# Modulation rounds of four chunks, one per column group, and an earlier eviction in the mLSTM

## The chip, the cores and the metric

The kernel runs on one core of a Trainium2 chip. The metric is the device time of one execution in microseconds (us). Engines are TensorE (PE; its weight loads are PEld), VectorE (DVE), ScalarE (ACT), GpSimd (POOL) and SyncE (SP). Each engine works through its own queue in order, and the engines meet only at semaphores. DMAs are issued by SP and ACT, in the order of their queues.

## The reference

Two layers of a diffusion transformer block over 512 latent tokens and 256 context tokens, 1024 features, all in float32. Each layer is a mixer and a SwiGLU feed-forward network (FFN). Layer 0 mixes by neighbourhood attention beside a convolution module, layer 1 by a chunkwise mLSTM in both directions. Ahead of each norm and behind each mixer or FFN stands a modulation by the condition vectors `c` (latent) and `c_ctx` (context):

```
s_lat, s_ctx = silu(c), silu(c_ctx)
for l in range(DEPTH):
    mod_lat = s_lat @ ada_w[l] + ada_b[l]      # 6 x 1024 values: shift, scale, gate, twice
    mod_ctx = s_ctx @ ada_w[l] + ada_b[l]
    h = rms_norm(x, g) * (1 + scale) + shift   # x and ctx, each with its own
    x = x + gate1 * mixer(h)
    x = x + gate2 * swiglu(modulate(x, ...))
```

`ada_w` has 2 x 1024 x 6144 entries, 48 MB: the two condition vectors are multiplied by it once, and nothing else uses it. In the mLSTM the queries and keys pass a short convolution (5 taps), a SiLU with bias and a rotary embedding (rope); values, output gate and input and forget gates come from the same projection.

## The kernel before

Activations lie feature-major: a tile holds 128 features by 768 tokens (512 latent, 256 context). A weight tile is a *row* of 128x1024 in `w`. SP loads it into one of two buffers `raw`; ACT copies it to `w_hi` in a rounded format (`split_hi`, line 556), DVE writes the rest to `w_lo` (`split_lo`, line 561), and TensorE makes three products, hi x hi, hi x lo and lo x hi (`product`, line 590; `ab_product`, line 2243; `ml_product`, line 2431; `block`, line 2120; `first_pair`, line 2086). The order of the work is written out by hand in each engine's program; there is no planner.

**Modulation chunks.** 96 chunks of `ada_w`, each 128x1024 (512 KB), give 128 modulation values each for both condition vectors. `ada_row` (line 2095) multiplies one chunk: eight float32 matmuls, one per 128 input features k, with the two vectors (padded to 32 columns, `sT`) as weights and 128 columns of the chunk moving. A matmul of 32 weight columns writes one of four groups of 32 PSUM partitions; matmul k goes to group k % 4, so that the eight partial products of a chunk lie in four groups, two added up in each. Chunk q of a round takes PSUM columns 128q to 128q + 127. ACT copies the round's columns to SBUF, and `ada_sums` (line 2102) adds up the groups and turns the result by one matmul per chunk: the copied 128x128 rows as weights, the two-column constant `fold` (ones at the partitions 0, 32, 64, 96 and 1, 33, 65, 97) moving. DVE adds the bias and writes `mod`. In the trace a float32 matmul is two records.

Chunks 0 to 15 are done at the start, in four rounds of four (copies at line 896, 128x512), each followed by two features' worth of the first two projections. Chunks 16 to 47 go through 16 rounds of two beside the attention; they stay as they are. Chunks 48 to 95, layer 1's, go through 16 rounds of three beside the down products of layer 0's FFN.

**Layer 0's FFN** has four groups of hidden features, 6, 6, 6 and 4 tiles. In each, pairs of gate and up tiles are computed (seven half products each, `block`, with sums in `p1s`, `u2s`, `u3s`, `u4s` of `scr`), and then eight down products o = 0 to 7 (`product`), whose results DVE adds to X (`residual`, line 1349). Behind even o stands a round's rows, behind odd o its sums. ACT issues a round's three loads (`ada_next`, line 762; buffers are both halves of `adaw`, which hold pair weights at other times, and `slot4_raw` in `scr`): those of a group's first round ahead of `second_half_silu` of its last pair, the others at o = 2, 4 and 6, behind the copy of the round before (`ada_copy`, line 767). In the last group ACT's queue also holds, at the end of each o, the square of the updated block of X (`x_updated`, line 699), for the next norm.

**Start of the mLSTM.** Products are counted from 0: 0 and 1 are queries and keys of the first head pair, 2 and 3 its values, 4 and on the next pair's. Products 2 to 15 all use the PSUM columns `G[0]`, so each waits until its predecessor is evicted (`ml_out`, lines 1134 to 1143). `short_conv` (line 1836) runs on DVE between the steps of the gates' prefix sums; `silus` (lines 1148 to 1150) waits for it, then loads the other activation table back. ACT's queue there: `ml_out(0)`, `ml_split(3)`, `ml_out(1)`, `silus(0)`, `ml_out(2)`, `ml_split(4)`, an Exp, `v_augmented(0, 0)` (line 1158), `ml_out(3)`. TensorE's: product 2 in parts between small gate matmuls, then product 3 in three parts with the rotation (`rotate`, line 2444) and the value transposes (line 2459) between them, key transposes (line 2470), product 4.

Of the kernel before, what the change touches and what calls it, by code (L numbers as in the profile page):

```python
# [147 lines left out]
def program(nc, A, out):  # L148
# [3 lines left out]
    with ctx:  # L152
# [81 lines left out]
        adaf = (adaw[:, 0], adaw[:, 1], slot4_raw)  # L234
# [33 lines left out]
        adr_0 = scr[:, 8192:9216].rearrange("p (a n) -> p a n", a=2)  # L268
# [99 lines left out]
        s_adf = [sem(f"ada_ffn{i}_loaded") for i in range(3)]  # L368
# [251 lines left out]
        ADQ = PSf[:, 5 * 512:5 * 512 + 6]  # L620
# [65 lines left out]
        def _(act):  # L686
# [34 lines left out]
            def ffn_first():  # L721
# [36 lines left out]
                def ada_next(r):  # L758

                    act.wait_ge(s_adm, 48 + 3 * r)  # L760
                    for i in range(3):
                        act.dma_start(adaf[i], A["ada"][48 + 3 * r + i]).then_inc(s_adf[i], 16)

                def ada_copy(r):

                    act.wait_ge(s_adm, 51 + 3 * r)
                    nc.scalar.activation(adr_f, PS[:, 4, 0:384], ACT.Copy).then_inc(s_adr, 1)
# [14 lines left out]
                for g, (f0, nf) in enumerate(GROUPS):  # L782
# [25 lines left out]
                    ada_next(4 * g)  # L808
                    second_half_silu(q)
                    pair_hi(q, q + 2 - f0)  # L810
# [5 lines left out]
                    for o in range(8):  # L816
                        if o and o % 2 == 0:
                            ada_next(4 * g + o // 2)
                        if g == 3 and o == 4:
                            act.wait_ge(s_gw, 32)  # L820
                            nc.scalar.activation(wg_hi.rearrange("p k n -> p (k n)"), wg_raw, ACT.Copy).then_inc(s_wgh, 1)
                        if o < 7 or g == 3:
                            split_hi(act, (R + o + 1) // 2, (R + o + 1) % 2)
                        else:
                            block_hi(act, q + 1, 0)
                            block_hi(act, q + 1, 1)
                        if o % 2:
                            ada_copy(4 * g + o // 2)
# [36 lines left out]
            def out_proj(layer):  # L865
# [11 lines left out]
                act.wait_ge(s_mod, (20, 36)[layer])  # L877
# [237 lines left out]
            act.wait_ge(s_mod, 23)  # L1115
# [179 lines left out]
        def _(dve):  # L1295
# [56 lines left out]
            def ffn_first():  # L1352
# [48 lines left out]
                def sums(q):  # L1401
# [3 lines left out]
                    dve.wait_ge(s_u4, q)  # L1405
                    V.tensor_tensor(u2s, partial(2), p1s, ALU.add).then_inc(s_u2, 1)
# [46 lines left out]
                def ada_mods(r):  # L1453
                    a = 48 + 3 * r
                    dve.wait_ge(s_ads, 21 + r)
                    b = small[:, SM["ada_b"][0]:SM["ada_b"][1]]
                    V.tensor_tensor(mod[:, a:a + 3], ADQ.rearrange("p (a s) -> p a s", s=2),
                                    b[:, a:a + 3, None].to_broadcast([128, 3, 2]), ALU.add).then_inc(s_mod, 1)
# [27 lines left out]
                for g, (f0, nf) in enumerate(GROUPS):  # L1486
# [38 lines left out]
                    for o in range(8):  # L1525
# [9 lines left out]
                        if g == 3:  # L1535
                            if o == 0:
                                dve.wait_ge(s_mod, 26)
# [7 lines left out]
                        if o % 2:  # L1545
                            ada_mods(4 * g + o // 2)
# [258 lines left out]
            dve.wait_ge(s_mod, 36)  # L1805
# [180 lines left out]
            short_conv(0, 1)  # L1986
            dve.wait_ge(s_g1, 6)
# [71 lines left out]
        def _(pe):  # L2059
# [39 lines left out]
            def ada_sums(adr, dst, nq=4):  # L2099

                for q in range(nq):
                    last = MM(dst[:, 2 * q:2 * q + 2], adr[:, 128 * q:128 * q + 128], cn("fold"), start=True, stop=True)  # L2102
                last.then_inc(s_ads, 1)

            def block(q, b):
# [7 lines left out]
                if g and b == 4:  # L2113
                    pe.wait_ge(s_mod, 20 + 4 * g)
# [8 lines left out]
            def ffn_first():  # L2123
# [6 lines left out]
                for g, (f0, nf) in enumerate(GROUPS):  # L2130
# [85 lines left out]
            for n in range(4):  # L2216
# [3 lines left out]
                for q in range(4):  # L2220
                    ada_row(ada_w0[n][:, q], 6 + n % 2, q)
# [5 lines left out]
                ada_sums(adr_0[:, n % 2], ADP[n])  # L2227
# [91 lines left out]
            for U in range(NU):  # L2319
# [33 lines left out]
                if 1 <= U <= ADA_R:  # L2353
                    pe.wait_ge(s_adr, 4 + U)
                    ada_sums(adr_m, ADM, 2)
# [50 lines left out]
            pe.wait_ge(s_mod, 36)  # L2406
# [292 lines left out]
```

## Time and profile before

| | |
|---|---|
| median of 3 runs | 1760.2 us (1758.24 to 1762.16) |
| profiled execution | 1756.63 us, span 1754.8 us, mean granted clock 0.982 |
| TensorE busy | 1662.7 us (95%) |
| VectorE, ScalarE, GpSimd busy | 1022.2, 668.8, 77.3 us |
| DMA | 177.86 MB, mean 101 GB/s |

The span is the time from the first to the last instruction of the profiled execution. A busy TensorE is one with a matmul in flight, not one at its peak. The granted clock is TensorE's, as a share of its full 2.4 GHz; 0.50 is 1.2 GHz. In rows, `PS` is PSUM; `<-ACT c_early L1143` says that the instruction waited until ScalarE's instruction at line 1143, which writes `c_early`, had ended. Stages by time: the start to 55 us, projections and attention to 364, output projection to 439, layer 0's FFN to 1009 (its down products at 545 to 605, 692 to 753, 840 to 900 and 962 to 1007), the mLSTM to 1318, layer 1's FFN from 1374.

### The profile page before, as it was taken

Reading aid. Unit: us, or ns where it says so; the run is one execution under the profiler, and the core shown is the slowest. Engines: PE = TensorE matmul, PEld = TensorE weight load, DVE = VectorE, ACT = ScalarE, POOL = GpSimd, SP = SyncE. Lnnn points to the kernel's source line nnn. Section 1 sums busy time; section 2 is a strip of 40 time slices with the busy share of each in tenths; the row PEclk is TensorE's granted clock in tenths of the full one; section 3 lists DMA queues with packets and bytes.
Section 4 is the critical chain, followed back from the end, with each engine's and each line's share of the span. In section 5 each row is a group of like instructions: output and inputs, shape, how many; then the busy total and the mean of one; then the engine's idle time right before and its main releaser. Section 6 shows DMA issues by size and latency. Waiting matters only on the chain.

```text
span 1754.8 us, 26390 instructions
## 1 busy us (share of the span) xinstructions
PE 1662.7 (95%) x10284; PEld 1406.8 (80%) x10284; DVE 1022.2 (58%) x1586; ACT 668.8 (38%) x1185; POOL 77.3 (4%) x118
## 2 busy tenths in 40 slices
PE   5999999889899999999999987999998899999997
PEld 4888877678699899899899766777776688888885
DVE  5787777434895487378457554766544534343434
ACT  4344444442542144134224332545563422222322
POOL 0321011000200000000000000000000000000000
PEclk9999999899999999999999988999999999999999
DMA  8713333111114323422432521111113233233333
GB/s 338 97 61 109 124 118 128 49 65 60 61 49 155 134 73 110 179 73 73 180 109 100 204 73 37 49 37 37 40 58 120 72 97 121 97 116 105 110 108 132
DMA packets 49558, 177.86 MB, mean 101 GB/s; under 512 B 5553, under 2 KB 5809, under 8 KB 49329
## 3 DMA queue, kind: packets, MB, share of 16 engines
q1 hardware_dynamic: 33712, 123.86, 21.2%
q10 hardware_dynamic: 14976, 51.52, 8.0%
q0 software_dynamic: 768, 1.08, 0.9%
q8 instruction: 70, 1.15, 0.3%
q14 instruction: 32, 0.25, 0.1%
HBM read 172.21 MB, written 4.19 MB: 101 GB/s over the span
## 4 chain that ended last, share of the span: by engine, by line
PE 86%; DVE 6%; ACT 4%; DMA 3%; issue 1%; SPq 0%; POOL 0%; ACTq 0%; DVEq 0%
PE PS L590 34%; PE PS L2120 16%; PE PS L2243 9%; PE PS L2431 7%; PE PS L2095 3%; PE PS L2286 2%; DMA scr<-in_ada 2%; PE PS L2086 2%; PE PS L2302 1%; PE PS L2519 1%; PE PS L2518 1%; PE PS L2102 1%; PE PS L2386 1%; PE PS L2182 1%; PE PS L2268 1%
## 5 line engine op out<-in xcount | busy, mean ns | idle before, releaser
L561 DVE TENSOR_TENSOR w_lo<-raw,w_hi 128x1024 fp32r<-128x1024 f32 x172 | 211.5, 1230 | 120.7 <-ACT w_hi L556 114.4
L556 ACT ACTIVATE w_hi<-raw 128x1024 fp32r<-128x1024 f32 x172 | 181.2, 1054 | 231.2 <-PE PS L590 180.9
L590 PE MATMUL PS<-c_hi,w_hi 128*128 128x512 f32 (+1 forms) x672 | 207.2, 363 | 6.7 <-DVE w_lo L561 5.6
L1349 DVE SCALAR_TENSOR_TENSOR X<-PS,mod,X 128x512 f32<-128x512 f32 (+1 forms) x120 | 75.7, 659 | 222.8 <-PE PS L590 206.4
L590 PE MATMUL PS<-c_lo,w_hi 128*128 128x512 f32 (+1 forms) x672 | 203.4, 357 | 0.0
L590 PE MATMUL PS<-c_hi,w_lo 128*128 128x512 f32 (+1 forms) x672 | 203.3, 357 | 0.0
L590 PE MATMUL PS<-h_hi,w_hi 128*128 128x512 f32 x368 | 139.2, 385 | 4.4 <-DVE w_lo L561 4.4
L590 PE MATMUL PS<-h_hi,w_lo 128*128 128x512 f32 x368 | 138.9, 384 | 0.0
L590 PE MATMUL PS<-h_lo,w_hi 128*128 128x512 f32 x368 | 138.8, 384 | 0.0
L590 PEld LDWEIGHTS PS<-c_hi,w_hi 128*128 128x128 f32 x672 | 111.2, 189 | 31.0 <-DVE w_lo L561 8.8
L1654 DVE SCALAR_TENSOR_TENSOR c_early<-X,small,c_early 128x798 f32<-128x798 f32 x120 | 126.0, 1050 | 2.9
L590 PEld LDWEIGHTS PS<-c_lo,w_hi 128*128 128x128 f32 x672 | 111.1, 189 | 18.9
L590 PEld LDWEIGHTS PS<-c_hi,w_lo 128*128 128x128 f32 x672 | 110.9, 189 | 19.2
L2120 PE MATMUL PS<-h_hi,w_hi 128*128 128x384 f32 x320 | 107.3, 335 | 0.0
L2120 PE MATMUL PS<-h_hi,w_lo 128*128 128x384 f32 x320 | 107.0, 334 | 0.0
L2120 PE MATMUL PS<-h_lo,w_hi 128*128 128x384 f32 x320 | 107.0, 334 | 0.0
L2431 PE MATMUL PS<-h_hi,w_hi 128*128 128x512 f32 (+1 forms) x264 | 85.5, 378 | 12.8 <-ACT c_early L1143 9.4
L590 PEld LDWEIGHTS PS<-h_hi,w_hi 128*128 128x128 f32 x368 | 67.9, 188 | 19.2 <-DVE w_lo L561 5.5
L2431 PE MATMUL PS<-h_hi,w_lo 128*128 128x512 f32 (+1 forms) x264 | 80.9, 361 | 0.0
L2431 PE MATMUL PS<-h_lo,w_hi 128*128 128x512 f32 (+1 forms) x264 | 80.6, 360 | 0.0
L590 PEld LDWEIGHTS PS<-h_lo,w_hi 128*128 128x128 f32 x368 | 67.9, 188 | 13.7
L590 PEld LDWEIGHTS PS<-h_hi,w_lo 128*128 128x128 f32 x368 | 67.9, 188 | 13.7
(346 smaller groups left out, 3099.1 us busy)
## 6 DMA issues: line engine op xcount, KB each, us to landing
raw<-in_w SPq DMA_DIRECT2D x192, 512.0 KB, 3.4
adaw<-in_ada ACTq DMA_DIRECT2D x64, 512.0 KB, 4.2
adaw<-in_w SPq DMA_DIRECT2D x20, 512.0 KB, 4.1
scr<-in_ada ACTq DMA_DIRECT2D x16, 512.0 KB, 6.7
scr<-in_ada SPq DMA_DIRECT2D x4, 1024.0 KB, 14.7
c_early<-in_ada SPq DMA_DIRECT2D x4, 1024.0 KB, 19.3
X<-in_xT SPq DMA_DIRECT2D x4, 768.0 KB, 6.8
X<-in_xT ACTq DMA_DIRECT2D x1, 3072.0 KB, 10.4
```

What stands on the lines that cost most here:

```text
L556: nc.scalar.activation(w_hi[:, j], raw[:, j].rearrange("p (k n) -> p k n", k=KT), ACT.Copy).then_inc(s_hi, 1)
L561: nc.vector.tensor_tensor(w_lo[:, j], raw[:, j].rearrange("p (k n) -> p k n", k=KT), w_hi[:, j].bitcast(f32), ALU.subtract).then_inc(s_lo, 1)
L590: last = nc.tensor.matmul(G[j][:, a:b], w[:, j, k], m[:, k, a:b], start=(n == 1), stop=(n == 3 * k_tiles))
L1349: i = V.scalar_tensor_tensor(out=xs, in0=G[j][:, a:b], scalar=gv, in1=xs, op0=ALU.mult, op1=ALU.add)
L1654: V.scalar_tensor_tensor(out=y, in0=src, scalar=w, in1=y, op0=ALU.mult, op1=ALU.add)\
L2086: last = MM(G[j][:, a:b], x[:, j, k], m[:, k, a:b], start=(k == 0 and n == 0), stop=(k == KT - 1 and n == 2))
L2095: last = MM(PS[g:g + 32, bank, 128 * q:128 * q + 128], sT[:, k], w[:, 128 * k:128 * k + 128], start=(k < 4), stop=(k >= 4))
L2102: last = MM(dst[:, 2 * q:2 * q + 2], adr[:, 128 * q:128 * q + 128], cn("fold"), start=True, stop=True)
L2120: last = MM(partial(b), x[:, k], m[:, k], start=(k == 0 and n == 0), stop=(k == 3 and n == 2))
L2243: last = MM(dst[:, a:b], w[:, p % 2, k], m[:, k, a:b], start=(k == 0 and n == 0), stop=(k == KT - 1 and n == 2))
L2286: last = MM(PS[0:size, 6 + h, 128 * n:128 * n + 128], Pb[:, U % 2, h, c:c + size], dg[:, U % 2, h], start=True, stop=True)
L2431: last = MM(dst[:, a:b], w[:, i % 2, k], m[:, k, a:b], start=(k == 0 and n == 0), stop=(k == KT - 1 and n == 2))
```

## The change

Rounds of four chunks everywhere but in the attention. `ada_four` does a round's 32 matmuls ordered by k, chunk q in column group q, so that each group holds one chunk, summed over all eight k, in the same 128 PSUM columns. The copy is then 128x128, and `ada_turned` turns all four chunks by one matmul, with two columns of each 32 of the identity moving. The FFN's 48 chunks go through 12 rounds at o = 0, 2 and 4 of each group; o = 6 has none. The fourth buffer lies on `u2s`, `u3s` and part of `u4s`; so the fourth load of a group's first round is issued behind `second_half_silu`, and DVE's `sums` of the next group wait for the last round's rows. In the mLSTM, ACT evicts product 2 and splits weight tile 4 ahead of the SiLUs, and product 3 and weight tile 5 ahead of the first value copy; DVE splits tiles 4 and 5 earlier to match, and TensorE runs products 3 and 4 whole.

```diff
-        adaf = (adaw[:, 0], adaw[:, 1], slot4_raw)
+        adaf = (adaw[:, 0], adaw[:, 1], slot4_raw, scr[:, 5 * HALF:5 * HALF + 1024])
...
-                def ada_next(r):
+                def ada_next(r, i0=0, i1=4):
-                    act.wait_ge(s_adm, 48 + 3 * r)
-                    for i in range(3):
-                        act.dma_start(adaf[i], A["ada"][48 + 3 * r + i]).then_inc(s_adf[i], 16)
+                    act.wait_ge(s_adm, 48 + 4 * r)
+                    for i in range(i0, i1):
+                        act.dma_start(adaf[i], A["ada"][48 + 4 * r + i]).then_inc(s_adf[i], 16)
...
-                    ada_next(4 * g)
+                    ada_next(3 * g, 0, 3)
                     second_half_silu(q)
+                    ada_next(3 * g, 3, 4)
                     pair_hi(q, q + 2 - f0)
...
-                        if o and o % 2 == 0:
-                            ada_next(4 * g + o // 2)
+                        if o in (2, 4):
+                            ada_next(3 * g + o // 2)
...
-                nc.scalar.activation(adr_0[:, n % 2], PS[:, 6 + n % 2], ACT.Copy).then_inc(s_adr, 1)
+                nc.scalar.activation(adr_0[:, n % 2], PS[:, 6 + n % 2, 0:128], ACT.Copy).then_inc(s_adr, 1)
...                                                  # ScalarE, mLSTM
             ml_out(1)
-            silus(0)
             ml_out(2)
             ml_split(4)
+            silus(0)
             act.wait_ge(s_g2, 18)
...
-            v_augmented(0, 0)
             ml_out(3)
             ml_split(5)
+            v_augmented(0, 0)
...                                                  # VectorE
+                    if q in FIRST[1:]:
+                        dve.wait_ge(s_adm, 48 + 12 * FIRST.index(q))
                     V.tensor_tensor(u2s, partial(2), p1s, ALU.add).then_inc(s_u2, 1)
...
             short_conv(0, 1)
+            ml_split(4)
             dve.wait_ge(s_g1, 6)
...
             rope(0)
-            ml_split(4)
             dve.wait_ge(s_g3, 4)
             decays(0)
+            ml_split(5)
             keys_weighted(0)
-            ml_split(5)
...                                                  # TensorE
+            def ada_four(ws, bank):
+                for k in range(KT):
+                    for q, w in enumerate(ws):
+                        last = MM(PS[32 * q:32 * q + 32, bank, 0:128], sT[:, k], w[:, 128 * k:128 * k + 128],
+                                  start=(k == 0), stop=(k == KT - 1))
+                last.then_inc(s_adm, 4)
+
+            def ada_turned(adr, dst):
+                pick = ident.rearrange("p (g r) -> p g r", g=4)[:, :, 0:2]
+                MM(dst.rearrange("p (g s) -> p g s", g=4), adr, pick, start=True, stop=True).then_inc(s_ads, 1)
...
-                        r = 4 * g + o // 2
-                        if o % 2 == 0:
+                        r = 3 * g + o // 2
+                        if o in (0, 2, 4):
                             pe.wait_ge(s_adr, 20 + r)
-                            for i in range(3):
+                            for i in range(4):
                                 pe.wait_ge(s_adf[i], 16 * r + 16)
-                                ada_row(adaf[i], 4, i)
-                        else:
+                            ada_four(adaf, 4)
+                        elif o in (1, 3, 5):
                             pe.wait_ge(s_adr, 21 + r)
                             pe.wait_ge(s_mod, 20 + r)
-                            ada_sums(adr_f, ADQ, 3)
+                            ada_turned(adr_f[:, 0:128], ADQ)
...
-                for q in range(4):
-                    ada_row(ada_w0[n][:, q], 6 + n % 2, q)
+                ada_four([ada_w0[n][:, q] for q in range(4)], 6 + n % 2)
...
-            ml_product(3, 0, 2)
+            ml_product(3)
             rotate(0)
-            ml_product(3, 2, 4)
             transpose_values(0, 0)
-            ml_product(3, 4, 8)
+            ml_product(4)
             transpose_keys(0)
-            ml_product(4)
             transpose_values(0, 1)
             ml_product(5, 0, 4)
```

The other lines fit counts to 12 rounds of four (waits for `s_mod` 36 become 32, and so on).

## Rows read from the trace of the kernel before

**Rows 1.** The page's chain that ended last, by engine (share of the span).
```profile
PE 86%; DVE 6%; ACT 4%; DMA 3%; issue 1%; SPq 0%; POOL 0%; ACTq 0%; DVEq 0%
```
**Rows 2.** Who TensorE waited for, whole span: us in total, times, longest us.
```profile
PE PS L2431 <- ACT c_early L1143: 9.4, 4, 8.1
...
PE PS L2095 <- DMA scr<-in_ada: 4.2, 4, 2.4
```
**Rows 3.** TensorE in order of time, mLSTM: start, us, line, out<-in, count [idle before].
```profile
1065.42 0.98 PE L2431 MATMUL PS<-h_hi,w_hi 128*128 128x512 f32 x2 [8.11 <-ACT c_early L1143]
...
1079.38 0.47 PE L2431 MATMUL PS<-h_hi,w_hi 128*128 128x512 f32 x1 [0.34 <-ACT c_early L1143]
...
1084.95 0.82 PE L2459 MATMUL PS<-const,c_early 128*128 128x128 f32 x6
1087.25 0.59 PE L2431 MATMUL PS<-h_hi,w_hi 128*128 128x512 f32 x2 [1.48 <-ACT c_early L1134]
```
**Rows 4.** ScalarE in order of time, start of the mLSTM.
```profile
1061.60 0.72 ACT L1148 ACTIVATE c_early<-c_early,small 128x512 f32<-128x512 f32 x1 [12.62 <-DVE c_early L1836]
...
1064.46 0.81 ACT L1143 ACTIVATE c_early<-PS 128x768 f32<-128x768 f32 x1
```
**Rows 5.** Chain in order of time, first FFN group: start us, us, what.
```profile
551.25 1.45 PE PS L2095 x48
...
559.25 0.56 PE PS L2102 x6
559.81 6.47 PE PS L590 x36
```
**Rows 6.** Stretches after TensorE's idle: us, engines' busy us, PEclk, DMA share, GB/s.
```profile
25.10:28.60 3.50, 3.50 (x64) 3.10 (x64) 3.50 (x5) 1.53 (x4) 0.00 (x0) 0.51 1.04 426
...
1065.40:1069.60 4.20, 4.18 (x13) 3.62 (x14) 0.00 (x0) 1.15 (x2) 0.00 (x0) 0.50 0.00 0
...
1340.10:1344.00 3.90, 3.90 (x17) 3.24 (x18) 2.50 (x3) 1.58 (x2) 0.00 (x0) 1.00 0.59 134
1379.80:1383.60 3.80, 3.80 (x9) 3.03 (x10) 3.80 (x7) 2.06 (x3) 0.00 (x0) 0.50 0.00 0
```
**Rows 7.** VectorE in order of time, mLSTM: first operation of the rope.
```profile
1070.70 0.69 DVE L1846 SCALAR_TENSOR_TENSOR scr<-PS,const 128x512 f32<-128x512 f32 x1 [8.68 <-PE PS L2444]
```
**Rows 8.** ScalarE by line and shape: count | busy us, mean ns.
```profile
L1016 ACT ACTIVATE c_hi<-PS 128x128 fp32r<-128x128 f32 x24 | 8.6, 357 | 25.9 <-PE PS L2302 25.9
...
L896 ACT ACTIVATE scr<-PS 128x512 f32<-128x512 f32 x4 | 2.4, 597 | 7.1 <-PE PS L2095 7.0
```
**Rows 9.** TensorE in order of time, the start: second and third round.
```profile
25.07 3.58 PE L2095 MATMUL PS<-scr,sT 128*32 128x128 f32 x64 [2.37 <-DMA scr<-in_ada]
...
37.37 1.02 PE L2102 MATMUL PS<-const,scr 128*128 128x2 f32 x8 [0.81 <-ACT scr L896]
```
**Rows 10.** Chain in order of time, last FFN group.
```profile
969.75 1.15 DVE X L1349 x2
...
971.79 5.55 DMA scr<-in_ada
...
978.03 4.45 PE PS L590 x24
...
990.35 4.45 PE PS L590 x24
...
1002.93 4.38 PE PS L590 x24
```
**Rows 11.** TensorE in order of time, last FFN group: second and third chunk's rows.
```profile
976.14 0.64 PE L2095 MATMUL PS<-adaw,sT 128*32 128x128 f32 x16 [0.53 <-DMA adaw<-in_ada]
977.39 0.65 PE L2095 MATMUL PS<-scr,sT 128*32 128x128 f32 x16 [0.60 <-DMA scr<-in_ada]
```
**Rows 12.** TensorE in order of time: the idle ahead of two of these stretches.
```profile
1340.08 0.50 PE L590 MATMUL PS<-c_hi,w_hi 128*128 128x512 f32 x1 [2.41 <-DVE w_lo L561]
...
1379.79 0.77 PE L2086 MATMUL PS<-h_hi,w_hi 128*128 128x512 f32 x1 [3.92 <-DVE h_lo L1317]
```

More of the change, by code:

```diff
@@ L267, in program @@
         ada_w0 = [v.rearrange("p (a n) -> p a n", a=4) for v in ada_w0]
-        adr_0 = scr[:, 8192:9216].rearrange("p (a n) -> p a n", a=2)
+        adr_0 = scr[:, 8192:8448].rearrange("p (a n) -> p a n", a=2)
         SPAN = LAT + CTX + 30
@@ L367, in program @@
         s_adl = [sem("ada0_loaded"), sem("ada1_loaded")]
-        s_adf = [sem(f"ada_ffn{i}_loaded") for i in range(3)]
+        s_adf = [sem(f"ada_ffn{i}_loaded") for i in range(4)]
         s_pw = [[sem(f"pair{e}_{c}_loaded") for c in "gu"] for e in range(2)]
@@ L619, in program @@
         ADM = PS[:, 7, 0:4]
-        ADQ = PSf[:, 5 * 512:5 * 512 + 6]
+        ADQ = PSf[:, 5 * 512:5 * 512 + 8]
         LAY_COLS = (BOTH, ONLY)
@@ L756, in pair_hi @@
                     hidden_hi(f)
-                def ada_next(r):
-                    act.wait_ge(s_adm, 48 + 3 * r)
-                    for i in range(3):
-                        act.dma_start(adaf[i], A["ada"][48 + 3 * r + i]).then_inc(s_adf[i], 16)
+                def ada_next(r, i0=0, i1=4):
+                    act.wait_ge(s_adm, 48 + 4 * r)
+                    for i in range(i0, i1):
+                        act.dma_start(adaf[i], A["ada"][48 + 4 * r + i]).then_inc(s_adf[i], 16)
                 def ada_copy(r):
-                    act.wait_ge(s_adm, 51 + 3 * r)
-                    nc.scalar.activation(adr_f, PS[:, 4, 0:384], ACT.Copy).then_inc(s_adr, 1)
+                    act.wait_ge(s_adm, 52 + 4 * r)
+                    nc.scalar.activation(adr_f[:, 0:128], PS[:, 4, 0:128], ACT.Copy).then_inc(s_adr, 1)
                 gate_silu(half - 1)
@@ L826, in ffn_first @@
                             block_hi(act, q + 1, 1)
-                        if o % 2:
-                            ada_copy(4 * g + o // 2)
+                        if o in (1, 3, 5):
+                            ada_copy(3 * g + o // 2)
                         if g == 3:
@@ L876, in out_proj @@
                 norm_rstd(w)
-                act.wait_ge(s_mod, (20, 36)[layer])
+                act.wait_ge(s_mod, (20, 32)[layer])
                 for k in range(KT):
@@ L1114, in _ @@
             norm_rstd(2)
-            act.wait_ge(s_mod, 23)
+            act.wait_ge(s_mod, 22)
             for k in range(KT):
@@ L1453, in ada_mods @@
                 def ada_mods(r):
-                    a = 48 + 3 * r
+                    a = 48 + 4 * r
                     dve.wait_ge(s_ads, 21 + r)
                     b = small[:, SM["ada_b"][0]:SM["ada_b"][1]]
-                    V.tensor_tensor(mod[:, a:a + 3], ADQ.rearrange("p (a s) -> p a s", s=2),
-                                    b[:, a:a + 3, None].to_broadcast([128, 3, 2]), ALU.add).then_inc(s_mod, 1)
+                    V.tensor_tensor(mod[:, a:a + 4], ADQ.rearrange("p (a s) -> p a s", s=2),
+                                    b[:, a:a + 4, None].to_broadcast([128, 4, 2]), ALU.add).then_inc(s_mod, 1)
                 dve.wait_ge(s_h, 16)
@@ L1536, in ffn_first @@
                             if o == 0:
-                                dve.wait_ge(s_mod, 26)
+                                dve.wait_ge(s_mod, 24)
                                 gain(2, sm("mix_g", 8, 8))
@@ L1544, in ffn_first @@
                                 split_lo(dve, (R + 9) // 2, 1)
-                        if o % 2:
-                            ada_mods(4 * g + o // 2)
+                        if o in (1, 3, 5):
+                            ada_mods(3 * g + o // 2)
                         if g == 3 and 0 < o < 7:
@@ L1804, in _ @@
             norm(2)
-            dve.wait_ge(s_mod, 36)
+            dve.wait_ge(s_mod, 32)
             gain(3, sm("ffn_g", 8, 8))
@@ L2097, in ada_row, with ada_sums @@
                 last.then_inc(s_adm, 1)
-            def ada_sums(adr, dst, nq=4):
-                for q in range(nq):
+            def ada_sums(adr, dst):
+                for q in range(2):
                     last = MM(dst[:, 2 * q:2 * q + 2], adr[:, 128 * q:128 * q + 128], cn("fold"), start=True, stop=True)
                 last.then_inc(s_ads, 1)
+            def ada_four(ws, bank):
[7 more added lines that the diff above has]
+                MM(dst.rearrange("p (g s) -> p g s", g=4), adr, pick, start=True, stop=True).then_inc(s_ads, 1)
             def block(q, b):
@@ L2113, in block @@
                 if g and b == 4:
-                    pe.wait_ge(s_mod, 20 + 4 * g)
+                    pe.wait_ge(s_mod, 20 + 3 * g)
                 if q == 0 and b in (1, 2, 4, 5):
@@ L2226, in _ @@
                 pe.wait_ge(s_adr, n + 1)
-                ada_sums(adr_0[:, n % 2], ADP[n])
+                ada_turned(adr_0[:, n % 2], ADP[n])
                 if n:
@@ L2354, in _ @@
                     pe.wait_ge(s_adr, 4 + U)
-                    ada_sums(adr_m, ADM, 2)
+                    ada_sums(adr_m, ADM)
                 if U < ADA_R:
@@ L2405, in _ @@
             pe.wait_ge(s_gf[1], R_ML // 2)
-            pe.wait_ge(s_mod, 36)
+            pe.wait_ge(s_mod, 32)
             for k in range(KT - 2):
```

## The prediction

> **What bounds the kernel now.** I read the page's chain first: 86% of the chain that ended last is TensorE [rows 1], so an edit pays only where TensorE itself gets shorter or where a hole in its queue closes. The next view is who TensorE waited for. Two of its waits touch this change [rows 2]: 9.4 us in all, 8.1 in one piece, for an eviction by ScalarE in the mLSTM; 4.2 us for loads of modulation weights into `scr`. Then I took each of the four places in order of time.
>
> **mLSTM start: the hole.** The mLSTM's weight tiles are counted from 0; the change speaks of the third, product 2. TensorE stands still for 8.11 us before product 3, until line 1143 has evicted product 2 [rows 3]. Product 2 ended at about 1056.7. Its eviction takes 0.81 us, but began only at 1064.46, because it stood behind two SiLUs, whose own wait for the convolution on VectorE had lasted 12.62 us [rows 4]. The change puts `ml_out(2)` and `ml_split(4)` ahead of the SiLUs. Step by step, with durations of before:
> - eviction 1056.76 to 1057.57, hand-over 0.15: product 3 starts at 1057.7, not 1065.42;
> - product 3 now runs whole and at full clock: its 48 matmuls at the rate of 36 in 6.47 us [rows 5] are 8.6 us, to 1066.3. Before, its first part ran at a granted clock of 0.50 [rows 6];
> - the rotation: 4 records of float32, an estimated 1.8 us (each at twice the 0.23 of product 4's matmuls below), to 1068.1. Its SiLUs still start at 1061.60 and end by 1063.2, three us before TensorE asks for them;
> - the value transposes 0.7, product 4 at 5.57 (1079.38 to 1084.95 in [rows 3]), key and value transposes 0.7 each: to 1075.8;
> - product 5 waits, as before, for an eviction behind the second value copy: 1.48 us [rows 3]. It starts at 1077.2 instead of 1087.25: **-10.1 us**.
>
> The cover, queue by queue. ScalarE: product 3's own eviction now stands behind SiLUs, a table load and one small Exp, over by about 1064.9; it is due at 1066.3. VectorE: the split of weight tile 4 goes ahead of the copy of the maxima rows, which delays that copy, and GpSimd's first row selection behind it, by 1.2 us; TensorE asks for that selection some 18 us later. The rope, six operations of 0.69 us [rows 7], runs when the first half of the rotation has come out, about 1067.5 to 1071.7; the key transposes want it at 1074.4, a slack of 2.7. From product 5 on everything stands to TensorE as before, so I carry the gain to the end. Bounds: -8.1 (the hole alone, low clock kept) to -10.8.
>
> **Start: four rounds.** The 32 row matmuls stay 32, now ordered by k with one chunk per column group. Both orders change the column group at every matmul, so I keep the price. After them the copy is 128x128 instead of 128x512: 357 ns instead of 597 [rows 8], -0.24. One matmul (2 records) replaces four (8 records): 8 records ran 1.02 us [rows 9], 0.13 each, and in the FFN 6 hold TensorE 0.56, 0.09 each [rows 5]; between the two, 0.11, six records fewer are -0.66. That is 0.9 a round. In the first round it is hidden, because the second waits for its weights until 25.07 [rows 9]; in the other three, copy and sums lie on the path: **-2.7 us** (bounds -1.5, sums alone counted at two thirds, to -3.3).
>
> **Layer-0 FFN, first three groups.** A round of three costs 1.45 us for rows and 0.56 for sums, with products on both sides and no wait [rows 5]: 4 x 2.01 = 8.04 a group. A round of four costs 1.45 x 4/3 = 1.93, and 2 records instead of 6, 0.19: 3 x 2.12 = 6.4. That is -1.65 a group, **-4.9 us** for three (-4.2 to -5.4). The loads are 48 as before, four in a burst. In these groups the next burst is issued right after the copy, with two products (13 us) before it is due, so I cost it at nothing; were that cover gone, the price would be the last group's. The fourth load of a group's first round is issued behind `second_half_silu`, because its buffer lies on the partial sums. The wait that this adds on VectorE, ahead of the next group's `sums` with all of the gate and up work queued behind it, is for a round that ended three products earlier: nothing. SP's reload of the pair buffer is released earlier than before. Fewer copies on ScalarE and fewer additions on VectorE lie beside products: nothing.
>
> **Layer-0 FFN, last group.** Here products have 24 matmuls (4.45 us), and ScalarE's queue holds, ahead of the next loads, the square of the block of X that the last product updated. So loads are issued only when that product has ended and its residual is in, and TensorE waits for them: after the product that ended at 969.73, the third chunk landed 5.55 us after its issue and the next product but one began at 978.03; the following two cycles are 7.87 (982.48 to 990.35) and 8.13 (994.80 to 1002.93) [rows 10]. The three chunks' rows ran as each landed, 1.25 us apart [rows 11]. With the change:
> - the first round: +0.5 of rows, and its late fourth load adds 0 to 1.25 (one chunk's spacing); I take 0.6;
> - two waiting cycles instead of three. Each gets one more chunk, +1.25, and the rows, which now wait for all four chunks, run after the landing: 1.93 instead of 0.65, +1.28. Together +2.53, twice, 5.1;
> - the third cycle goes: 8.13 becomes one product and the sums, 4.65: -3.5.
>
> That is +2.7 at full clock. But TensorE's wait is now in one piece: from the end of a product to the landing 8.30 - 0.65 + 1.25 = 8.9 us, less the product and sums beside it (4.65): 4.25 us idle, in the second cycle 3.8. Idle of 3.92 us was followed by 3.8 us at a granted clock of 0.50, the lower of its two levels (1.2 of 2.4 GHz); idle of 2.41 us left it at 1.00, one of 2.37 us did not [rows 6, 9, 12]. I take the nearest, 3.92: both cycles resume at the low level. 64 records took 3.58 us there [rows 9] instead of 1.93, and a bit of the next product is slow too: 1.9 each, +3.8. **+6.5 us** in all (bounds +1.5 to +8).
>
> On this the Trainium skill, page "TensorE: Matmul & The Clock Gate", section "HAM oscillation — how this bites in real kernels", speaks against the change: it tells of a kernel whose bursts of matmuls each wait for a DMA, and each begin at the low clock. By that rule the total is -11, without it -15. The trace agrees for the idle of 3.92 us, and leaves it open for those near 2.4.
>
> **Sum.** -10.1 - 2.7 - 4.9 + 6.5 = -11.2 us. The profiled execution took 1756.6 (span 1754.8 and 1.8 around it), so it would take 1745.4. The median of the three runs is 1760.2, 3.6 above; the same difference from it gives 1749.
>
> **Rivals.**
> 1. The clock stays at its full level in one or both of the last group's cycles, as after the idle of 2.41 us: -13 to -15, 1745 to 1747. For it: the old cycles, with waits of about half a us between rows, kept the clock up. Against: every idle of 3.9 us and more that I read lowered it. 27%.
> 2. The mLSTM's hole is half refilled. The rotation now stands behind all of product 3, and product 4 behind the rotation; if the SiLUs, the rope or the eviction of product 3 come later than reckoned, by more than their slacks of 2 to 3 us, TensorE waits again. Half the gain gone: -6, 1754. Against: convolution and SiLUs keep their times, and TensorE comes to them later. 10%.
> 3. The other side: the rounds lose the overlap of column groups. A row matmul costs 1.45/48 = 0.03 us a record, while six 128-column records that use all columns take 0.82, 0.137 each [rows 3]. If four accumulations side by side ran one after another, a round of 64 records would cost 8.7 instead of 1.93, 16 rounds +108: 1857. It decides from 0.7 us a round on, where it eats the 11 us. Against: the column group changes at every matmul in both orders, with the same weights (32 columns) and operand shapes. 3%.
>
> **How the numbers follow.** Forecast 57%, rivals 27, 10 and 3%, and 3% for gains that all fall at their lower bounds, with no change left that could be told (0.2%, 3.5 us, is about what a measurement of this kernel can tell from none). Faster: 57 + 27 + 9 = 93%; same 4%; slower 3%. The predicted time is the forecast's, 1749. The range goes down to 1743 (rival 1, with the terms near their best) and up to 1754.5 (rival 2, or +8 in the last group with a hole only partly closed).
>
> **What would show it.** After: no wait of TensorE over 1 us before product 3, and the one of about 1.5 before product 5 still there; the mLSTM from product 5 on some 10 us earlier relative to product 2. At the start 0.9 us less between rows and products in rounds two to four. In groups one to three, 6 records of sums become 2, three times a group. In the last group two idles of about 4 us ended by loads, the rows behind them at 0.50, and the stretch from its first to its last product about 6 us longer. Wrong would be: rounds of four at more than 2.2 us at full clock, idle of TensorE before the rotation or product 4, or a last group no longer than before.

## The result, and the profile after

The changed kernel took 1742.7 us (median of four runs, 1738.7 to 1743.6), beside 1759.2 us for the kernel before in the same comparison: ratio 0.9905, 95% interval 0.9883 to 0.9926, so 16.7 us less (13.0 to 20.6). It is faster, as forecast, but by more than the forecast's 11.2 us; the time lies 6.3 us below the predicted 1749 and 0.3 us below the range.

The profiled execution of the changed kernel took 1738.7 us (span 1736.7), 18.1 us of span less than the profiled one of before. First the mLSTM, as the chain of work in order of time has it (start us, us, what):

```profile
1049.24 0.82 ACT c_early L1144
...
1050.20 8.72 PE PS L2446 x48
1058.92 1.72 PE PS L2459 x4
...
1061.29 5.48 PE PS L2446 x24
...
1069.57 2.55 PE PS L2446 x13
```

The hole of 8.11 us ahead of product 3 [rows 3] is gone: the eviction (L1144) runs when product 2 ends, and product 3 follows as one piece of 48 matmuls. Product 5 starts at 1069.57 instead of 1087.25. The mLSTM's first matmul is 7.4 us earlier, so the new order itself gave 10.3 of the 17.7 us.

Who TensorE waited for, whole span, of the changed kernel (us in total, times, longest us), against [rows 2]:

```profile
PE PS L2112 <- DMA scr<-in_ada: 14.8, 4, 5.3
...
PE PS L2446 <- ACT c_early L1144: 1.5, 3, 0.6
PE PS L2446 <- ACT c_early L1135: 1.5, 1, 1.5
```

The wait for the eviction fell from 9.4 to 1.5 us; the one for modulation loads into `scr` rose from 4.2 to 14.8. Of the 14.8, 3.7 us are one wait at the start (2.4 before); the other 11.0 sit in the last FFN group, as its chain shows, against [rows 10]:

```profile
943.16 5.64 DMA scr<-in_ada
...
948.94 1.95 PE PS L2112 x64
...
957.89 6.09 DMA scr<-in_ada
...
964.11 3.64 PE PS L2112 x64
967.75 5.35 PE PS L590 x24
...
975.64 7.06 DMA scr<-in_ada
...
982.84 3.64 PE PS L2112 x64
986.47 4.60 PE PS L590 x24
...
991.19 8.72 PE PS L590 x48
```

All three rounds now end a wait for a load: TensorE stands idle for 1.42, 4.33 and 5.29 us ahead of them. The 64 records of the second and third then take 3.64 us, nearly twice the 1.95 of the first. They ran at the lower clock level, as the second's stretch shows (us; busy us of PE, PEld, DVE, ACT and POOL; PEclk, which is the granted clock; DMA share; GB/s):

```profile
964.11:967.75 3.64, 3.64 (x65) 3.26 (x65) 0.79 (x1) 0.00 (x0) 0.00 (x0) 0.50 0.55 205
```

In the first three groups no load is waited for. Chain of the first group, against [rows 5]:

```profile
541.98 1.88 PE PS L2112 x64
543.86 6.56 PE PS L590 x36
550.42 0.12 PE PS L2119 x2
550.54 6.47 PE PS L590 x36
...
565.57 6.46 PE PS L590 x36
...
580.58 12.82 PE PS L590 x72
```

Last the start, against [rows 9]: the copy takes 0.29 us and the turn 0.36 us, where the four sums took 1.02.

```profile
33.31 1.93 PE PS L2112 x64
...
35.27 0.29 ACT scr L897
...
35.69 0.36 PE PS L2119 x2
```

The span cut into stages, from the start of the first matmul of each, in us, for both kernels and four profiles of the study below. ("Out-projection" counts here from its first `product`, 383.88 us in the kernel before; the pair of weight tiles ahead of it, from 364, belongs to the row above.)

| stage | before | changed | changed again | start alone | FFN alone | mLSTM alone |
|---|---|---|---|---|---|---|
| launch to attention | 55.39 | 51.93 | 52.51 | 52.27 | 55.81 | 55.55 |
| attention to out-projection | 328.49 | 325.00 | 328.44 | 328.14 | 328.45 | 328.04 |
| out-projection to FFN | 61.74 | 59.39 | 59.39 | 59.39 | 60.35 | 60.90 |
| FFN to its first group's products | 99.23 | 99.26 | 99.24 | 103.00 | 99.26 | 99.23 |
| groups one to three | 413.82 | 406.78 | 406.78 | 413.82 | 407.38 | 413.82 |
| last group to mLSTM | 57.90 | 66.81 | 69.65 | 58.54 | 65.96 | 59.11 |
| mLSTM to end | 738.23 | 727.53 | 727.89 | 738.74 | 736.39 | 727.25 |

Between the first two columns the 18.1 us are -3.5, -3.5, -2.3, 0, -7.0, +8.9 and -10.7. The second and third of these, together 5.8 us, lie in stages that the change doesn't touch.

### The profile page after: what moved, and what is told of

Same layout as the page of the kernel before. It is cut to its first block, busy times and chain, and to the rows that moved or that the text cites. A ratio compares the mean times of both kernels' runs of the same rounds, so it can differ in the third digit from the quotient of the medians.

```text
span 1736.7 us, 26197 instructions
## 1 busy us (share of the span) xinstructions
PE 1645.0 (95%) x10188; PEld 1394.0 (80%) x10188; DVE 1021.2 (59%) x1582; ACT 663.0 (38%) x1181; POOL 77.7 (4%) x118
## 3 DMA queue, kind: packets, MB, share of 16 engines
HBM read 172.21 MB, written 4.19 MB: 102 GB/s over the span
## 4 chain that ended last, share of the span: by engine, by line
PE 87%; DVE 4%; ACT 3%; DMA 3%; issue 1%; SPq 0%; ACTq 0%; DVEq 0%
PE PS L590 34%; PE PS L2136 16%; PE PS L2258 9%; PE PS L2446 7%; PE PS L2089 2%; PE PS L2301 2%; DMA scr<-in_ada 2%; PE PS L2112 2%; PE PS L2317 1%; PE PS L2534 1%; PE PS L2533 1%; PE PS L2401 1%; PE PS L2098 1%; PE PS L2198 1%; DVE w_lo L561 1%
## 6 DMA issues: line engine op xcount, KB each, us to landing
scr<-in_ada SPq DMA_DIRECT2D x4, 1024.0 KB, 14.8
X<-in_xT ACTq DMA_DIRECT2D x1, 3072.0 KB, 10.3
```

## Experiments

The first question is where those 5.8 us come from. In the kernel before (first fence) and the changed one (second) TensorE in order of time shows the same two idles, of the same length:

```profile
326.50 1.12 PE L2302 MATMUL PS<-scr 128*64 128x128 f32 x8 [2.23 <-ACT scr L1007]
...
383.88 1.01 PE L590 MATMUL PS<-c_hi,w_hi 128*128 128x512 f32 x2 [2.27 <-DVE w_lo L561]
```

```profile
323.07 0.66 PE L2317 MATMUL PS<-scr 128*64 128x128 f32 x8 [2.23 <-ACT scr L1008]
...
376.93 0.61 PE L590 MATMUL PS<-c_hi,w_hi 128*128 128x512 f32 x2 [2.27 <-DVE w_lo L561]
```

Behind them the same matmuls take 1.12 and 1.01 us before, 0.66 and 0.61 after: the granted clock fell in one execution and not in the other. Theory A: that is chance, execution by execution. Rival B: the earlier start brings it about every time. Three kernels with one part each, and the changed kernel once more, tell them apart and price the parts.

**The start alone.** Only the four rounds at the start:

```diff
-                for q in range(4):
-                    ada_row(ada_w0[n][:, q], 6 + n % 2, q)
+                ada_four([ada_w0[n][:, q] for q in range(4)], 6 + n % 2)
...
-                ada_sums(adr_0[:, n % 2], ADP[n])
+                ada_turned(adr_0[:, n % 2], ADP[n])
```

> Only the four rounds at the start are turned by one matmul; the FFN's rounds and the mLSTM's order are those of the kernel before. Theory A (the rounds save what their own rows show; TensorE's granted clock in the attention differs from one execution to the next by chance): rows of the out-projection start 3.4 us earlier than in the kernel before, or up to 7 where the clock happens to stay full; over the rounds of timing the gain is about 3.4 us, ratio 0.998. Rival B (the earlier start moves the idles of 2.1 to 2.3 us in the attention to where the clock stays full, in every execution): the out-projection starts 6.9 us earlier, the FFN 9.3 us earlier, no row of the attention runs at a granted clock of 0.50, and the gain is about 9.3 us, ratio 0.9947.

Measured: ratio 0.9976 (0.9960 to 0.9991), -4.2 us (-1.6 to -7.0). The idle of 2.23 us at 323.10 was followed by a low clock there (1.12 us), so B's "every execution" is out; the out-projection started 3.5 us earlier, 0.1 off A's number. From there to the FFN it saved another 2.35 us, and lost 3.8 us ahead of the first group (103.00 beside 99.23 in the table), to something that neither theory had (last section).

**The FFN's rounds alone.**

```diff
-                    for i in range(3):
-                        act.dma_start(adaf[i], A["ada"][48 + 3 * r + i]).then_inc(s_adf[i], 16)
+                    for i in range(i0, i1):
+                        act.dma_start(adaf[i], A["ada"][48 + 4 * r + i]).then_inc(s_adf[i], 16)
```

> Only the rounds inside the layer-0 FFN are of four chunks and turned by one matmul; the start and the mLSTM's order are those of the kernel before. Up to the FFN the program is the same. Theory A: the first three groups save 2.35 us each (7.0), the last is 8.3 to 8.9 us longer: the whole is 1 to 2 us slower, ratio 1.001, and the attention's low-clock stretches come or go by chance. Rival B: the attention keeps the low clock at the same three places as in the kernel before (some 326 to 332, 346 to 350 and 384 to 387 us), and the sum is the same 1 to 2 us slower. My forecast on record has -4.9 and +6.5 here, ratio 1.001 as well; which of the two terms was off is read from the start of each group's products.

Measured: ratio 0.9997 (0.9983 to 1.0011), -0.5 us (-3.0 to +1.9): by itself the FFN's part of the change is worth nothing that could be told. The table has why: groups one to three 6.4 us shorter (7.0 less some 0.5 in one round that waited for a load), the last stretch 8.1 us longer. On the clock, A again: with the program of before up to here, the low clock behind the 2.27 us ahead of the out-projection did not come (0.62 us).

**The mLSTM's order alone.**

```diff
+            ml_out(2)
             silus(0)
...
-            ml_product(3, 0, 2)
+            ml_product(3)
```

(and the splits, transposes and value copies that move with them)

> Only the mLSTM's order is that of the changed kernel; all rounds are those of the kernel before. Theory A and my forecast: product 5 starts 10.1 to 10.3 us earlier relative to the mLSTM's first matmul, the gain carries to the end, ratio 0.994 (-10.3 us). The rival of the half refilled hole: -6 us, ratio 0.9966. Rival B on the clock: low clock in the attention at the three places of the kernel before; theory A: by chance there or not.

Measured: ratio 0.9940 (0.9918 to 0.9962), -10.5 us (-6.7 to -14.4). Its chain:

```profile
1057.72 8.72 PE PS L2431 x48
...
1077.09 3.01 PE PS L2431 x16
```

Product 3 at 1057.72 and product 5 at 1077.09; the prediction had 1057.7 and 1077.2. The half refilled hole is out.

**The changed kernel again.** No edit.

> The changed kernel as it is, timed in more runs and profiled once more. Theory A (the extra gain in the attention between the two first profiles is the granted clock's chance in one execution): the ratio to the kernel before comes out at the sum of the parts without it, -3.4 (start) -7.0 (FFN groups one to three) +8.6 (last group) -10.3 (mLSTM) = -12.1 us, ratio 0.9931; in the new profile some of the idles of 2.1 to 2.3 us in the attention and ahead of the out-projection are followed by a granted clock of 0.50. Rival B (the change itself keeps the clock up there): ratio 0.9905 or less again, about -17 us, and no such row.

Measured: 1743.5 us (six runs), ratio 0.9914 (0.9896 to 0.9932), -15.1 us (-12.0 to -18.3). It lies between A's 0.9931 and B's 0.9905, and its interval holds both, so the timing decides nothing. In its profile the clock is low again behind the first idle, which B excludes, and full behind the second:

```profile
323.64 1.12 PE L2317 MATMUL PS<-scr 128*64 128x128 f32 x8 [2.23 <-ACT scr L1008]
...
380.95 0.61 PE L590 MATMUL PS<-c_hi,w_hi 128*128 128x512 f32 x2 [2.27 <-DVE w_lo L561]
```

Over the twelve profiles of before, after and the study, the clock fell during the idle of 2.23 us in eight. In three more it fell 0.8 to 1.0 us after TensorE had resumed, as here in the rounds of three with early loads (columns as in the stretch above):

```profile
323.27:324.00 0.73, 0.73 (x10) 0.56 (x12) 0.19 (x1) 0.73 (x3) 0.00 (x0) 1.00 0.00 0
324.10:327.40 3.30, 3.30 (x15) 2.27 (x14) 1.77 (x6) 0.95 (x4) 0.00 (x0) 0.50 0.00 0
```

Only the first profile of the changed kernel kept the full clock through that stage. The idle of 2.27 us was followed by the low clock in three profiles and not in nine. Of the nine with the new start, eight kept the clock at this second place, of the three without it one: whether the new start helps there stays open.

**Early loads.** The changed kernel with each burst issued behind the copy that frees its buffers, ahead of the square of the updated block of X:

```diff
-                        if o in (2, 4):
-                            ada_next(3 * g + o // 2)
...
                             ada_copy(3 * g + o // 2)
+                            if o < 5:
+                                ada_next(3 * g + o // 2 + 1)
```

> The changed kernel, but each burst of four loads in the layer-0 FFN is issued right behind the copy that frees its buffers, ahead of the square of the updated block of X. In groups one to three that is the same order. In the last group the second burst is issued some 4.6 us and the third some 6 us earlier. Theory: TensorE's idles of 4.33 and 5.29 us before those rounds go, or leave under 1 us, and with them the low clock behind them (rows 1.95 us instead of 3.64 and 3.63, the next product 4.5 instead of 5.4): about 13 us less than the changed kernel, ratio to the kernel before 0.983 (some 1729 us). Rival: the loads or the weights of the products are what limits this group (the burst lands late because it shares the DMA engines with the product weights): the idles only move to the products, and the gain against the changed kernel is under 5 us, ratio 0.988.

Measured: 1733.6 us, ratio 0.9858 (0.9837 to 0.9880), by the ratios 8 to 10 us below the changed kernel, between theory and rival. The last group's chain:

```profile
962.73 8.85 DMA scr<-in_ada
...
971.72 1.99 PE PS L2112 x64
...
975.06 8.27 DMA scr<-in_ada
...
983.47 1.95 PE PS L2112 x64
```

Idles of 1.57 and 0.91 us are left of 4.33 and 5.29, the rows take 1.99 and 1.95 us instead of 3.64, and last group to mLSTM takes 55.4 us instead of 66.8. So the queue position of the loads was the price, and with it the clock. But the last load lands 8.3 to 8.9 us after its issue (6.1 to 7.1 before), so part of the earlier issue is lost again. That is the share of the rival; that the product weights slow these loads, as it says, was not tested.

**Spread rounds.** On top of that, the last group's rounds behind products 0, 3 and 6:

```diff
+TURNED = ((1, 3, 5),) * 3 + ((1, 4, 7),)
...
-                        if o in (0, 2, 4):
+                        if o + 1 in TURNED[g]:
```

> The kernel with the early loads, and in the last group of the layer-0 FFN the three rounds stand behind products 0, 3 and 6 instead of 0, 2 and 4, each turned behind the next product. Theory (what is left of idle there is the landing of four chunks, 8.5 to 10 us from the first issue, against two products and a turn of 9.1 us): with two products and more between the copy and the next rows, the idles of 1.57 and 0.91 us before the second and third round go; the last group takes 43.6 us instead of 46.1, ratio to before 0.9845. Rival: the third round behind product 6 is late for the next norm or delays the last products, and the gain is nothing or a loss.

Measured: 1731.6 us, ratio 0.9848 (0.9829 to 0.9867). Timing doesn't part it from the early loads; the trace does, with 52.3 us instead of 55.4 from last group to mLSTM. Its chain goes from product to rows without a load in the second and third round:

```profile
959.07 8.71 PE PS L591 x48
967.78 1.88 PE PS L2114 x64
...
974.22 8.70 PE PS L591 x48
982.92 1.88 PE PS L2114 x64
```

**Rounds of three, loads early.** Start and mLSTM of the changed kernel, FFN rounds of the kernel before, with

```diff
                             ada_copy(4 * g + o // 2)
+                            if o < 7:
+                                ada_next(4 * g + o // 2 + 1)
```

> Start and mLSTM as in the changed kernel, but the FFN's rounds are the four rounds of three of the kernel before, each with its four-row sums, and their loads are issued early, right behind the copy. Theory: the last group loses its waits too (44 to 45 us instead of 49.2), so that rounds of three are not longer there than rounds of four with early loads (46.1); groups one to three are the 2.35 us longer each that they were before: about 5 us slower than the kernel with early loads, ratio 0.9888. Rival: with three chunks a round, loads still land late, the last group stays near 49 us, and the ratio is 0.991 or more.

Measured: 1736.3 us, ratio 0.9880 (0.9859 to 0.9901), as the theory had it. No round waits; last group to mLSTM takes 52.7 us, 2.7 less than with early rounds of four at the old places, though it has a round more. In groups one to three it pays its 413.8 us instead of 406.8. Even so it comes out below the changed kernel (0.9905 and 0.9914): the four groups up to the mLSTM take 466.6 us, beside 473.6 and 476.4 there. By these stages the place of the loads in the queue was worth more in the FFN than the size of the rounds; the timed intervals just overlap.

**Rounds of three in the last group only**, loads where they were:

```diff
+    return 48 + 4 * min(r, 9) + 3 * max(0, r - 9)
...
+                                if g == 3:
+                                    ada_row(adaf[i], 4, i)
```

> The changed kernel, but the last group of the layer-0 FFN keeps the four rounds of three of the kernel before, with their loads where they were; groups one to three keep rounds of four. It prices the last group alone. My term on record was +6.5 us there; the profiles say +9 (from the last group's first product to the mLSTM's first matmul 57.9 us in the kernel before, 66.8 and 69.7 in two profiles of the changed one). Theory: that stretch falls back to 57.9 to 59 us, the time is 8 to 11 us below the changed kernel, ratio to before 0.986. If +6.5 was right and the rest of the gain is elsewhere: 6 to 7 us, ratio 0.988. Rival (the mLSTM or the norm behind it takes the gain back): no change against the changed kernel, ratio 0.9914.

Measured: 1739.1 us, ratio 0.9878 (0.9852 to 0.9905), by the ratios 5 to 6 us below the changed kernel. That excludes the rival only weakly, and doesn't part 6.5 from 9. The trace has 61.1 us for last group to mLSTM, 5.7 and 8.5 less than the two profiles of the changed kernel, and more than the expected 59: at 979.54 TensorE had waited 1.74 us for a load, and the product behind those rows took 5.97 us instead of 4.45:

```profile
973.54 5.95 DMA scr<-in_ada
979.54 0.65 PE PS L2104 x16
980.18 5.97 PE PS L595 x24
```

**TensorE kept busy.** The early loads, and while TensorE waits for a normalisation it runs matmuls that the next product overwrites:

```diff
+            def keep_busy(n):
+
+                for _ in range(n):
+                    MM(G[0][:, 0:LAT], w_hi[:, 0, 0], w_hi[:, 0, 0:4], start=True, stop=True)
...
+                    keep_busy({1: 26, 3: 16}.get(w, 0))
...
+            keep_busy(26)
```

> The kernel with the early loads, and TensorE runs matmuls whose result is overwritten while it waits for a normalisation: 26 of 128x512 ahead of the layer-0 FFN's first pair and ahead of the mLSTM's first products, 16 ahead of the layer-1 FFN's first pair. Nothing else changes. If idle time of TensorE is what lowers the granted clock behind it, the rows behind these three places run at 1.00 and not at 0.50 for their first 4 to 5 us: 2 to 2.5 us less at each of the last two; ahead of the FFN the wait for the next weights takes most of it back, so 4 to 6 us less in all than with the early loads alone, ratio 0.983. Rival: the clock falls there for another reason (it falls in the same place whatever TensorE did before): the rows stay at 0.50 and the time stays, ratio 0.9858, or the added matmuls run past the end of the wait and cost up to 1 us at each place.

Measured: 1728.3 us, ratio 0.9830 (0.9811 to 0.9848), as expected. Stretches behind the three waits, first with the early loads alone, then kept busy:

```profile
444.00:448.00 4.00, 4.00 (x14) 3.34 (x13) 4.00 (x9) 2.25 (x4) 0.00 (x0) 0.50 0.00 0
1008.00:1013.00 5.00, 5.00 (x16) 3.55 (x17) 5.00 (x10) 2.24 (x4) 0.00 (x0) 0.51 0.19 73
1362.00:1365.00 3.00, 3.00 (x10) 2.35 (x9) 3.00 (x5) 1.53 (x3) 0.00 (x0) 0.59 0.02 5
```

```profile
439.00:443.00 4.00, 4.00 (x24) 3.49 (x23) 4.00 (x9) 2.25 (x4) 0.00 (x0) 1.00 0.00 0
1001.00:1006.00 5.00, 5.00 (x29) 3.85 (x28) 5.00 (x11) 2.43 (x5) 0.00 (x0) 1.00 0.15 57
1354.20:1357.20 3.00, 3.00 (x13) 2.46 (x14) 3.00 (x5) 1.45 (x2) 0.00 (x0) 1.00 0.00 0
```

The clock goes from 0.50, 0.51 and 0.59 to 1.00: at these three places it is the idle that lowers it. That this gave the 5 us is the difference of two comparisons, whose intervals just overlap.

**Both mended.** Spread rounds, early loads and TensorE kept busy together; no new edit.

> Spread rounds in the last group, early loads, and TensorE kept busy at the three normalisations, together. Theory (they act at different places): what the kept-busy kernel gained over the early loads (5 us) and what the spread rounds gained (2 to 3 us) add up: 1725 to 1727 us, ratio 0.9815. Rival: the two gains overlap, because the wait for the next weights behind the normalisation takes the earlier start back: 1728 us or more, ratio 0.983.

Measured: 1725.6 us, ratio 0.9812 (0.9787 to 0.9836): 33 us below the kernel before, about twice the change's own gain. The theory's number, though the rival's 0.983 lies inside the interval.

## Why the prediction was right or wrong

The direction held, and so did each term in kind; the gain they add up to was too small. The step that failed is the price of a round in the FFN's first three groups. Beside it, all stages that the change doesn't touch stood at nothing, without a reason.

| term | forecast | first two profiles | other evidence |
|---|---|---|---|
| mLSTM start | -10.1 | -10.3 | product 5 at 1077.09 with this part alone, 1077.2 forecast |
| start rounds | -2.7 | -3.5 | -3.2, mean of nine profiles with them against three without |
| groups one to three | -4.9 | -7.0 | -7.0 again; -6.4 alone |
| last group | +6.5 | +8.9 | +8.3, mean of three profiles with rounds of four against four with rounds of three, loads late in all |
| attention, out-projection | 0 | -5.8 | -1.9, the same means |

**mLSTM: right**, step by step: eviction, product 3 whole at 8.72 us (8.6), the wait of 1.48 us before product 5 kept. The rows of products that had run undisturbed elsewhere were the right measure.

**Start: right**, a little small: a round lost 0.66 us of turn, as forecast, and 0.3 us of copy instead of 0.24.

**Groups one to three: the step that failed**, in size: -4.9 us forecast (bounds -4.2 to -5.4), -7.0 measured. I scaled the rows and the turn of a round of four from those of a round of three, 2.12 us beside 2.01, so that each of the three that stay was 0.11 dearer. It is not. From the start of the product behind one turn to that of the product behind the next stand two products and one round: 15.03 us in the changed kernel (550.54 to 565.57 above) and 15.03 in the kernel before (from 559.81 [rows 5]):

```profile
574.84 6.46 PE PS L590 x36
```

And the round that goes was worth more than its own pieces: two products with nothing between them take 12.82 us (580.58 above), so a round costs 2.21, not 2.01. That is -2.2 us a group; with 0.1 in the gate and up work behind it, -2.35 instead of -1.65: 2.1 us in three. The cover of the loads, costed at nothing, held in both profiles of the changed kernel, but not in all: with the FFN alone a round of the first group waited 0.52 us.

**Last group: right in kind, too cheap** (+8.9, mean +8.3, bounds +1.5 to +8). Both cycles resumed at the low clock, as the forecast had it against rival 1. The Trainium skill, page "TensorE: Matmul & The Clock Gate", section "HAM oscillation — how this bites in real kernels", describes bursts of matmuls that each start slow behind a wait for a DMA; the trace agrees at both (idles of 4.33 and 5.29 us). Taken apart at the product behind each round, the first round cost +1.9 us (forecast 1.1: the late fourth load was waited for 1.42 us, where I took 0.6), the second cycle +4.1 (4.4), the third +6.4 (4.4: the idle was 5.29 us, not 3.8, as the load took 7.06 us), the cycle that goes -4.1 (-3.5), the norm behind it +0.6. A second profile was dearer still: its first round idled 2.41 us and fell to the low clock too (64 records in 3.46 us).

**Attention: what the prediction had no term for.** I carried the traced execution's time into stages that nobody touched. These were not constant: the clock behind idles of about 2.2 us differed from one execution to the next. The traced execution of before had drawn the low level at both places shown, that of after at neither; 5.8 of the 18.1 us between the two profiles lie there. The attention's 3.5 came back in none of the eight other profiles with the new start (327.5 to 328.5 us), the out-projection's 2.3 at least in part in seven of them (59.4 to 60.4). The timed gain exceeds my sum by 3.9 to 5.5 us. This term at its mean (-1.9), groups one to three (-2.1) and the start (-0.5), less the last group (+1.8), make 2.7 of them; the rest is inside the intervals (some 3 us to either side) and has no cause that I can show. The three parts timed alone add up to -15.2 us.

**The base.** I added 11.2 us of gain to a median of three runs, 1760.2. In three later comparisons the kernel before had medians of 1757.7 (24 runs), 1757.8 and 1759.2 (11 each), with single runs from 1752.9 to 1765.6. So 1 to 2.5 us of the 6.3 were in the base.

The chance of 27% for a full clock in the last group's cycles went to something that did not happen, and the low end of the range, 1743, had been built on it. That the time came out near it was luck: the reasons were others.

## What to carry to other kernels

Price an interruption by the distance between the neighbours on either side of it, not by its own row. When a batch grows, look at where in the queue its loads are issued: waiting for four landings instead of three cost more in the last group than the saved round gave, until the issue moved ahead of work that did not need the order. And compare stages that a change doesn't touch before reading a gain from two profiles: what differs there is how much a single execution can be trusted.

## What the runs showed of the hardware that was not expected

- The same idle, 2.23 us in the same place of programs that are alike up to it but for the rounds at the start, was followed by the lower clock level (1.2 GHz) in eleven of twelve executions, and at the full level (2.4 GHz) TensorE ran on for up to 1.0 us in three of these before the clock fell. The two executions of one program, the changed kernel, differ there. The Trainium skill, page "TensorE: Matmul & The Clock Gate", section "What's actually happening", says that one kernel's slow matmuls vary between runs with the phase at its start. The trace agrees that they vary; that the phase is the cause, no run here shows. In the 46 later runs of the kernel before (1752.9 to 1765.6 us) the time goes with the run's mean granted clock: 0.982 to 0.984 in the six fastest, 0.976 to 0.979 in the six slowest (correlation -0.89).
- One VectorE operation took 3.2 us longer beside one of GpSimd's. VectorE of the profile with the start alone, GpSimd of the same, and VectorE of the changed kernel, in order of time:

```profile
458.85 4.42 DVE L561 TENSOR_TENSOR w_lo<-raw,w_hi 128x1024 fp32r<-128x1024 f32 x1 [3.41 <-ACT w_hi L556]
```

```profile
453.73 8.46 POOL L527 TENSOR_TENSOR c_early<-h_hi,h_lo 128x1536 f32<-128x1536 f32 x2 [154.37 <-DVE h_lo L1317]
```

```profile
455.00 1.40 DVE L561 TENSOR_TENSOR w_lo<-raw,w_hi 128x1024 fp32r<-128x1024 f32 x1 [3.05 <-ACT w_hi L556]
456.33 5.06 DVE L1360 TENSOR_TENSOR c_early<-h_hi,h_lo 128x1536 f32<-128x1536 f32 x1
```

The split of a weight tile, 1.21 us elsewhere, took 4.42 us beside GpSimd's second operation and ended 1.1 us after it. TensorE waited 4.19 us for the split, and its next 4.7 us ran at a granted clock of 0.50; this is where the start alone lost its 3.8 us ahead of the FFN's groups. In the changed kernel the split got through in 1.40 us, and the operation behind it took 5.06 us instead of 1.75, as it did in the kernel before; TensorE's waits there were 1.21 and 0.93 us (1.94 and 0.93 before). The profile of the early loads has a long split too (4.01 us). The Trainium skill, page "SBUF — State Buffer", section "Terms", says that the two engines share a pair of ports that one of them holds for a whole instruction. The lengths fit that; no run here took GpSimd's operation away.
